# Expert selection turned and gates placed by one product per token tile in a two-layer hybrid diffusion step

**Profile.** How to read it: one execution, slowest core, us unless ns; L and a number is a source line. 1 busy time by engine, 2 the same in 40 slices (tenths; PEclk the granted TensorE clock), 3 DMA queues, 4 the chain that set the end, 5 groups by cost and what they waited for, 6 DMA issues and landing times.

```text
span 1084.8 us, 15490 instructions
## 1 busy us (share of the span) xinstructions
PE 1035.5 (95%) x6128; PEld 571.5 (53%) x6128; DVE 369.2 (34%) x1101; ACT 255.2 (24%) x565; POOL 28.4 (3%) x40
## 2 busy tenths in 40 slices
PE   3899999999999999999989999999899999999996
PEld 2446655686565435544444565557656544445444
DVE  3232033266271323213352300525726232312335
ACT  2310022253223101111143001333533211111114
POOL 0000000001000000000010000000100000000001
PEclk9999999999999999999999999999999999999998
DMA  9935452297539999999952344525451999999981
GB/s 381 409 117 225 181 205 69 79 422 287 232 144 398 398 421 421 406 408 422 400 233 78 156 165 155 233 79 228 180 233 45 406 385 421 420 412 406 423 340 59
DMA packets 36681, 300.46 MB, mean 277 GB/s; under 512 B 4256, under 2 KB 4512, under 8 KB 6272
## 3 DMA queue, kind: packets, MB, share of 16 engines
q1 hardware_dynamic: 34992, 293.37, 66.6%
q0 software_dynamic: 1616, 6.07, 1.5%
HBM read 296.27 MB, written 3.15 MB: 276 GB/s over the span
## 4 chain that ended last, share of the span: by engine, by line
PE 91%; DVE 4%; DMA 2%; issue 1%; ACT 1%; DVEq 0%; SPq 0%; ACTq 0%
PE ps L1484 20%; PE ps L1021 18%; PE ps L1540 10%; PE ps L1031 10%; PE ps L1192 8%; PE ps L1307 5%; PE ps L955 4%; PE ps L1334 3%; PE ps L1336 2%; DMA xT<-in_x 1%; PE ps L1280 1%; DMA ring<-in_w_mod 1%; PE ps L1164 1%; PE ps L1364 1%; DVE xT L2206 1%
## 5 line engine op out<-in xcount | busy, mean ns | idle before, releaser
L1021 PE MATMUL ps<-ring,hT 128*128 128x512 f32 (+1 forms) x480 | 196.1, 566 | 2.4 <-DVE hT L1967 1.4
L1484 PE MATMUL ps<-ring,arena 128*64 128x512 f32 x576 | 178.5, 593 | 2.8 <-issue 2.8
L1021 PEld LDWEIGHTS ps<-ring,hT 128*128 128x128 f32 x480 | 90.1, 190 | 101.0 <-issue 93.2
L1484 PE MATMUL ps<-slot,arena 128*64 128x512 f32 x336 | 123.2, 593 | 0.0
L2206 DVE SCALAR_TENSOR_TENSOR xT<-ps,modT,xT 128x128 f32<-128x128 f32 (+1 forms) x288 | 97.4, 411 | 64.7 <-PE ps L1192 55.5
L1031 PE MATMUL ps<-hT,ring 128*128 128x384 f32 x320 | 105.5, 488 | 0.0
L1484 PEld LDWEIGHTS ps<-ring,arena 128*64 128x64 f32 x576 | 56.4, 137 | 76.3 <-issue 76.3
L1192 PE MATMUL ps<-mixT,ring 128*128 128x384 f32 x256 | 83.4, 487 | 1.6 <-ACT mixT L1807 1.6
L1031 PEld LDWEIGHTS ps<-hT,ring 128*128 128x128 f32 x320 | 60.1, 190 | 41.9 <-issue 2.1
L1540 PE MATMUL ps<-ring,arena 128*64 128x512 f32 x256 | 78.9, 596 | 0.0
L2460 DVE TENSOR_TENSOR hT<-ps,arena 128x512 f32<-128x512 f32 x16 | 11.1, 692 | 187.8 <-PE ps L1484 187.8
(11 more groups left out here) (356 smaller groups left out, 1168.5 us busy)
## 6 DMA issues: line engine op xcount, KB each, us to landing
ring<-in_w_mod SPq DMA_DIRECT2D x23, 2048.0 KB, 11.3
ring<-in_w_up SPq DMA_DIRECT2D x38, 1024.0 KB, 12.0
ring<-in_w_gate SPq DMA_DIRECT2D x34, 1024.0 KB, 9.8
ring<-in_w_down SPq DMA_DIRECT2D x32, 1024.0 KB, 15.0
ring<-in_w_in SPq DMA_DIRECT2D x13, 2048.0 KB, 8.8
slot<-in_w_gate SPq DMA_DIRECT2D x24, 1024.0 KB, 9.5
slot<-in_w_down SPq DMA_DIRECT2D x22, 1024.0 KB, 12.7
slot<-in_w_up SPq DMA_DIRECT2D x18, 1024.0 KB, 13.1
```

Of the source, the lines that this page charges most:

```text
L1021: mm = pe.matmul(p[:, 0:n], hT[:, k, t * P:(t + 1) * P], w[:, k, c0:c0 + n], start=(k == 0), stop=(k == KT - 1))
L1484: mm = pe.matmul(out[which][64 * s:64 * s + 64, :], xg[:, k, cols[s]], w[i][:, k % 4, :], start=(k == 0), stop=(k == KT - 1))
```

**Starting point.**

- median of three runs: 1086.4 us (1084.15 to 1089.44)
- the profiled execution: 1087.14 us
- its span, first to last instruction: 1084.8 us
- granted TensorE clock, mean share: 0.995
- expert stage, layer 0: about 315 to 551 us of the span
- expert stage, layer 1: about 836 to 1072 us

**Task.**

```python
def hier_moe(h, w_rg, b_rg, w_re, b_re, w_gate, w_up, w_down):
    ...
    w = jax.nn.softmax(top_v, axis=-1) * gp[tok, g_top][:, None]
    eid = g_top[:, None] * EXPERTS_PER_GROUP + top_i
    gates = jnp.sum(jax.nn.one_hot(eid, N_EXPERTS, dtype=F32) * w[..., None], axis=1)
    a = jax.nn.silu(jnp.einsum('nd,edf->nef', x, w_gate)) * jnp.einsum('nd,edf->nef', x, w_up)
    y = jnp.einsum('nef,efd->nd', a * gates[..., None].astype(a.dtype), w_down)
    return y.reshape(shp)
```

**Patch.** One product per token tile takes the place of a turn and a small product. A new tile `ident_gates` holds, per token tile, 128 columns of the identity and 32 of the split gates side by side. The selection is the stationary side, the 160 columns the moving one, so the first 128 columns of the result are the selection turned and the last 32 the gates of that tile. The tiles are no longer summed by PE: DVE's reduction runs over tile and part. POOL fills the identity columns once, between its first load and the five that follow.

```diff
-        gates_split = over("gates_split", "route", 0, [P, 3, 32])
+        ident_gates = sb("ident_gates", [P, 3, PLACED], F32R)
+        gates_split = ident_gates[:, :, P:PLACED]
...
             first.bk.wait_full(pool, ("mq", 0))
+            pool.tensor_copy(ident_gates[:, :, 0:P], ident[:, None, :].broadcast_to((P, TILES, P))).then_inc(ident_copied, 1)
             load(first, early[:, E_CACHEV:], a["early"][0, :, E_CACHEV:])
...
-                    for t in range(TILES):
-                        pe.transpose(p[:, t * P:(t + 1) * P], sel[:, t, pair_cols], ident)
                     if j == 0:
+                        pe.wait_ge(ident_copied, 1)
                         pe.wait_ge(ly.jobs_ready, ly.number + 1)
                         count = pe.value_load(jobs[0:1, 0:1], min_val=1, max_val=OVERFLOW)
                     for t in range(TILES):
-                        mm = pe.matmul(p[:, NT:NT + 32], sel_r[:, t, pair_cols], gates_split[:, t, :],
-                                       start=(t == 0), stop=(t == 2))
+                        mm = pe.matmul(p[:, t * PLACED:(t + 1) * PLACED], sel_r[:, t, pair_cols], ident_gates[:, t, :],
+                                       start=True, stop=True)
...
-                    drain(("selT", j), act.copy(selT[:], p[:, 0:NT]))
+                    placed = p[:, 0:TILES * PLACED].rearrange("p (t n) -> p t n", t=TILES)
+                    drain(("selT", j), act.copy(selT[:].rearrange("p (t n) -> p t n", t=TILES), placed[:, :, 0:P]))
...
-                        both = p[half_rows, NT:NT + 32].rearrange("p (b e) -> p b e", b=2)[:, :, 2 * j + s]
-                        ins = dve.tensor_reduce(gate_slot[half_rows, :], both, AX.X, ALU.add)
+                        placed = p[half_rows, 0:TILES * PLACED].rearrange("p (t n) -> p t n", t=TILES)
+                        parts_of_gate = placed[:, :, P:PLACED].rearrange("p t (b e) -> p t b e", b=2)[:, :, :, 2 * j + s]
+                        ins = dve.tensor_reduce(gate_slot[half_rows, :], parts_of_gate, AX.XY, ALU.add)
```

More of the change, by code:

```diff
@@ L43 @@
 SLOTS = 15
+PLACED = 160
 PAIRS = 8
@@ L729, in build @@
         pads_ready = sem("pads_ready")
+        ident_copied = sem("ident_copied")
         dve_chain, act_chain, loop_chain = (sem(n) for n in ("dve_chain", "act_chain", "loop_chain"))
```

**Forecast.** PE was taken to bound the kernel, busy for 95% of the span and holding 91% of the last chain. Savings of 2.4 us less 0.1 for reduces gave 2.3 us off the 1086.4 median: 1084.1 us, range 1081.0 to 1087.4.

**After the run.** New time over old: 0.9944, so faster.

The changed kernel takes **1080.9 us** (median of 7 runs, 1079.95 to 1082.86) against 1087.17 for the kernel before (7 runs, 1084.15 to 1090.1); the ratio is 0.9944, with a 95% interval of 0.9928 to 0.9959. A second measurement of the same kernel gave 0.9955 (0.9939 to 0.9971). So it is faster by about half a per cent, 5 to 6 us where 2.3 were forecast; the first median lies 0.1 us under the low end of the range. Its profiled execution took 1082.86 us, with a span of 1080.9 us and a mean granted clock of 0.993.

A forecast was written before the change was run, and what follows sets the result against it.

The forecast's parts named there:

- low end of the range: Whole kernel: the forecast range ran from 1081.0 to 1087.4 us, so its low end is 1081.0 us.
- what the products cost: Selection on PE, each pair: six products take 0.62 us, three new ones 0.34 to 0.36; 0.30 us saved.
- The 69 ns: Selection on PE: by this spacing three products would cost 0.21 us and save 0.41; the prediction went by 0.11 us rows.
- a loss of a cheap turn: Rival, three products of each pair: float32 turn becomes four passes, 8.8 us more over two layers, 1095.2 us; chance 3%.
- the reason given: Pair 0: the activation's turns wait 0.17 us for DVE's product of gate and up, released by U's end; gain 0.
- where 0.1 us was set: DVE's reduces in pairs 5 to 7: six numbers per row instead of two, 12 x 8 ns, at most 0.55 us.
- I take 0, as the gap looks like DVE working off its waits: Pairs 5 to 7, 0.12 us before DVE's reduces: taken as no wait for the selection; otherwise up to 0.7 us gained.
- Block m = 0 is long on its bank when DVE reaches it: Pairs 5 to 7: scatter block m = 0 is ready before DVE's first add, so selection products lie beside DVE's chain; gain 0.
- the first rival: All pairs but the first gain, as m = 6 does not really wait for DVE: 4.2 us, 1082.2 us; chance 12%.
- the prediction's signs: Changed profile, pairs 5 to 7: wait for DVE before m = 6 of some 0.6 us in place of 0.34.
- a change of over 5 us from a place outside the experts: Listed among the signs that would show the prediction wrong, in the changed profile.
- The forecast's 2.4 us from pairs 1 to 4: Pairs 1 to 4 of both layers: the saving arrives in 4 of 8 pairs, 8 x 0.30 us.

The follow-up runs named there:

- three products ahead: The changed kernel with three more small products of 32 columns on PE ahead of the selection's three in each pair; 1088.91 us, ratio 1.0017.
- three products behind m = 0: The changed kernel with three more small products on PE behind the scatter of m = 0, in pairs 1 to 7; 1083.8 us, ratio 0.9977.
- small products first: The kernel before, with its three small gate products ahead of the three turns and in a bank of their own; 1084.61 us, ratio 0.9983.
- change, 135 idle, other bank order: The changed kernel with 135 idle instructions at PE's start, m = 6 put into bank 1 and m = 7 into bank 6; 1078.75 us, ratio 0.9932.
- change, 3 idle per pair: The changed kernel with six satisfied waits, packed into three idle instructions, behind the selection's products of every pair; 1081.51 us, ratio 0.9962.

**Why the prediction was right and wrong.**

**Right: what the products cost.** 0.34 us were forecast for the three and 0.32 measured, at 0.107 us each. The 69 ns that the Trainium skill's page "TensorE: Matmul & The Clock Gate", section "Back-to-back issue gap", has for an isolated product of 160 columns did not show, and neither did a loss of a cheap turn. Pairs 1 to 4 gained 0.24 to 0.31 each, with 0.30 forecast: 2.2 us for 2.4. Pair 0 gained nothing, for the reason given. The reduces cost nothing more, where 0.1 us was set.

**Wrong: pairs 5 to 7.** The step that failed is "I take 0, as the gap looks like DVE working off its waits", and with it "Block m = 0 is long on its bank when DVE reaches it". The gap of 0.12 us between the product's end and the reduces was a wait for the selection, whose end the reduces followed by 0.13 us. The prediction compared two recorded ends that lay 0.02 us apart, and one of them is a modelled end of PE. The wait was also larger than it looked: without it DVE starts the reduce 0.08 us ahead of the recorded end of the product, so the reduces could move by 0.20 us. The Trainium skill's page "Perfetto Trace Analysis", section "DVE / Act Engine Instruction (TENSOR_ADD, Activation, etc)", has such a record run from the start of the arithmetic to the acknowledged write, and in these rows the next instruction's start lies ahead of that end. The first add hung on PE as well, by scatter m = 0, within 0.06 us. That m = 6 waits for DVE was read correctly; that DVE's chain starts from U alone was not. The runs with the three products ahead of and behind m = 0 show it from both sides: 0.32 us lost in each such pair, and none. So the first rival's sum of 14 pairs came nearest (4.2 forecast, 3.6 measured), although its reason, that m = 6 doesn't wait for DVE, is false. The wait ahead of m = 6 in these pairs stayed at 0.36 us, where the prediction's signs had it grow to 0.6.

**Not seen: the pauses at pair 3.** The prediction named "a change of over 5 us from a place outside the experts" as what would make it wrong; 2.0 us came from a place inside them that it never looked at, the two waits named "issue" ahead of the G products, under the 1% of the chain. The change removes 48 products and 96 of PE's instructions, and so moves layer 1's stop out of the way. This part of the gain is no merit of the new product but luck: idle instructions ahead of the old kernel do more. The forecast's 2.4 us from pairs 1 to 4 came with 2.2; the 1.4 us from pairs 5 to 7 and the 2.0 us from the pauses, which bring the time to the low end of the range, were no part of it.

Here is how far that is shown. The stop's place in layer 1 follows the count of instructions, in five programs, one of them foretold; it stands with a transfer of 16 KB of instructions. The Trainium skill's page "Advanced Engine Details and Errata", section "ISA Cache", has instructions held in lines of 16 KB, 256 instructions. The packet's size agrees with it, and so does the distance of the packets in the kernel before, where PE issues 241 instructions on average from one packet to the next (12314 in 51 intervals), not counting those that its branches skip. No run here shows how many lines PE holds. Open stays when a transfer starts: in layer 0, with 5299 and 5300 instructions ahead of the branch, it began 0.71 us before the end of the down products in the kernel before, but 2.48 us before it with the small products first, and the pauses were 2.28 and 0.53 us. Nor does the count alone give the length of a stop: with 11225 it was 0.54 and 0.36 us in two programs, and with 11249 there was none.

**The sum against the time.** The medians alone hide the pauses: those of the change with 0, 33, 66 and 135 idle instructions lie within 0.6 us, though their pauses run from 0.5 to 2.0 us. But the 154 executions on record differ in mean granted clock, from 0.990 to 0.998, and fitted with one level for each program and one slope they are 1.03 us longer for each 0.001 less. Compared so, at equal clock, every program lies within 0.6 us of the sum of its pairs and pauses; the table has what each takes less than the kernel before.

| us less than before | pairs | pauses | sum | at equal clock, 95% interval |
|---|---|---|---|---|
| the change, both measurements | 3.6 | 2.0 | 5.6 | 6.1 ± 0.4 |
| change, 33 idle | 3.7 | 2.9 | 6.6 | 6.1 ± 0.6 |
| change, 66 idle | 3.6 | 2.2 | 5.8 | 5.3 ± 0.5 |
| change, 135 idle | 3.7 | 3.5 | 7.2 | 6.9 ± 0.6 |
| change, 135 idle, other bank order | 4.8 | 3.7 | 8.5 | 8.0 ± 0.6 |
| change, 3 idle per pair | 3.2 | 2.7 | 5.9 | 6.0 ± 0.6 |
| three products ahead | -1.0 | 0.0 | -1.0 | -1.2 ± 0.5 |
| three products behind m = 0 | 1.0 | 1.2 | 2.2 | 2.2 ± 0.5 |
| before, small products first | 0.3 | 1.6 | 1.9 | 2.1 ± 0.5 |
| before, 95 idle | 0.0 | 4.1 | 4.1 | 4.6 ± 0.6 |

Pairs and pauses are read from one profiled execution of each program, two for the change. What makes up the last half microsecond stays open.

**What to carry to other kernels.**

A short gap between two instructions of one engine is a wait until it is shown to be none: look what other engine's last instruction ends beside it, and remember that without a wait the next one may start ahead of the recorded end. Where two chains from PE end within 0.1 us of each other, shortening only one of them is worth almost nothing, and shortening what stands ahead of both is worth the whole. And before a gain of a few microseconds is put down to an edit, compare the starts pair by pair over the whole span: an edit that changes the number of instructions can move a pause that has nothing to do with it.

**What the hardware showed.**

- In the kernel before, PE stopped for 1.8 and 2.3 us at the entry into pair 3, behind its branch over a skipped loop, beside one packet of 16 KB of instructions; the packet took 1.06 us, and in all programs that stopped PE went on 2.35 to 2.79 us behind the packet's start. 95 idle instructions at the start of the program took both stops away.
- A reduce of 64 x 6 numbers took 158 ns, the same as one of 64 x 2, and with nothing to wait for it began 0.08 us ahead of the recorded end of the 0.69 us product before it.
- The stretch at half clock lay at 34 to 38 us in one execution of the changed kernel and at 408 us in another of the same program.
